# A decoder layer step on one core: the high parts of the last eight split weight tiles move to GpSimd, their low parts to VectorE

**Profile.** How to read it: one execution, slowest core, us unless ns; L and a number is a source line. 1 busy time by engine, 2 the same in 40 slices (tenths; PEclk the granted TensorE clock), 3 DMA queues, 4 the chain that set the end, 5 groups by cost and what they waited for, 6 DMA issues and landing times.

```text
span 279.8 us, 6165 instructions
## 1 busy us (share of the span) xinstructions
PE 270.1 (97%) x2147; PEld 236.5 (85%) x2147; DVE 188.1 (67%) x453; ACT 168.7 (60%) x387; POOL 84.5 (30%) x100
## 2 busy tenths in 40 slices
PE   7999999999999999999998999999999999999992
PEld 2789998998997887998776999999998976767892
DVE  4695886599844545946337877777867794927773
ACT  5884569532692323188987677797786663628621
POOL 4557604310302042243042875342450510000000
PEclk9999999999999999999999999999999999999998
DMA  6989796469899969504462117104008404040043
GB/s 227 326 267 241 171 252 126 146 196 270 216 310 265 291 215 288 185 0 153 150 220 93 37 40 225 42 0 152 0 20 294 162 0 150 2 150 0 21 179 121
DMA packets 29986, 43.39 MB, mean 155 GB/s; under 512 B 3027, under 2 KB 22483, under 8 KB 29956
## 3 DMA queue, kind: packets, MB, share of 16 engines
q1 hardware_dynamic: 26226, 29.76, 36.7%
q0 software_dynamic: 3728, 13.24, 15.2%
q10 hardware_dynamic: 2, 0.00, 0.0%
HBM read 39.59 MB, written 3.41 MB: 154 GB/s over the span
## 4 chain that ended last, share of the span: by engine, by line
PE 74%; ACT 10%; DVE 5%; DMA 5%; issue 2%; SPq 1%; DVEq 0%; ACTq 0%
PE Z L1494 12%; PE Z L1499 12%; PE Z L1495 12%; PE T L1411 4%; PE O L1635 4%; DMA w_raw<-in_w_in 4%; PE S L1536 3%; PE Z L1449 2%; PE S L1449 2%; PE S L1450 2%; PE Z L1451 2%; PE S L1451 2%; PE Z L1450 2%; PE O L1571 2%; ACT w_hi L815 2%
## 5 line engine op out<-in xcount | busy, mean ns | idle before, releaser
L1494 PE MATMUL Z<-act_hi,w_hi 128*128 128x288 f32 (+1 forms) x344 | 89.7, 294 | 0.4 <-ACT zvs L892 0.3
L1495 PE MATMUL Z<-act_lo,w_hi 128*128 128x288 f32 (+1 forms) x344 | 88.2, 288 | 0.0
L1494 PEld LDWEIGHTS Z<-act_hi,w_hi 128*128 128x128 f32 x344 | 64.8, 188 | 2.6 <-issue 1.6
L1495 PEld LDWEIGHTS Z<-act_lo,w_hi 128*128 128x128 f32 x344 | 64.9, 189 | 0.0
L708 POOL TENSOR_TENSOR w_lo<-w_raw,w_hi 128x1024 fp32r<-128x1024 f32 x16 | 38.3, 2396 | 57.6 <-ACT w_hi L815 57.6
L1499 PE MATMUL Z<-act_hi,w_lo 128*128 128x256 f32 (+1 forms) x336 | 48.9, 288 | 0.0
L1499 PEld LDWEIGHTS Z<-act_hi,w_lo 128*128 128x128 f32 x336 | 44.9, 188 | 0.0
L815 ACT ACTIVATE w_hi<-w_raw 128x1024 fp32r<-128x1024 f32 x32 | 33.5, 1051 | 15.4 <-DMA w_raw<-in_w_out 10.1
L1059 DVE TENSOR_TENSOR w_lo<-w_raw,w_hi 128x1024 fp32r<-128x1024 f32 x15 | 18.1, 1211 | 16.2 <-ACT w_hi L815 16.2
L965 ACT ACTIVATE probs<-S,nmax 128x128 f32<-128x128 f32 (+3 forms) x32 | 16.6, 523 | 14.4 <-DVE nmax L1285 14.3
L1172 DVE STREAM_TRANSPOSE kT<-k_ring 128x1024 f32<-128x1024 f32 x16 | 19.8, 1236 | 0.4 <-PE S L1536 0.3
(11 more groups left out here) (274 smaller groups left out, 561.4 us busy)
## 6 DMA issues: line engine op xcount, KB each, us to landing
w_raw<-in_w_in POOLq DMA_DIRECT2D x10, 1024.0 KB, 7.2
k_ring<-in_cache_k SPq DMA_DIRECT2D x64, 128.0 KB, 4.3
v_ring<-in_cache_v SPq DMA_DIRECT2D x64, 128.0 KB, 3.4
w_raw<-in_w_out SPq DMA_DIRECT2D x8, 512.0 KB, 4.4
x_sb<-in_x_prompt SPq DMA_DIRECT2D x4, 512.0 KB, 5.5
x_res<-in_x_prompt SPq DMA_DIRECT2D x4, 512.0 KB, 5.3
out<-y_sb SPq DMA_DIRECT2D x8, 256.0 KB, 2.0
w_raw<-in_w_in SPq DMA_DIRECT2D x2, 512.0 KB, 7.5
```

What stands on the lines that cost most here:

```text
L1494: mm(out, wh[:, k, :], act_hi[:, k, cols], start=(k == 0), stop=False)
L1495: mm(out, wh[:, k, :], act_lo[:, k, cols], start=False, stop=False)
```

**Old kernel.**

- median of 3 runs: 280.58 us (280.38 to 280.93)
- profiled execution: 281.49 us, span 279.8 us
- PE busy: 270.1 us (97%)
- VectorE (DVE) busy: 188.1 us (67%)
- ScalarE (ACT) busy: 168.7 us (60%)
- GpSimd (POOL) busy: 84.5 us (30%)
- in the stretch 170 to 200 us: PE, DVE, ACT, POOL: 30.0, 23.4, 23.7, 13.0 us
- granted TensorE clock in that stretch: 1.00

**Reference program.**

```python
def hybrid_layer(x, attend, g_pre, w_in, g_sgu, w_sp, b_sp, w_out, g_post):
    h = rms_norm(x, g_pre)
    z = h @ w_in                                 # 1024 -> 3072 columns
    q, k, v, ga, u, vs, gg = jnp.split(z, [...], axis=-1)
    att = attend(q, k, v)                        # block-sparse causal attention
    gm, v_rows = gmlp_branch(u, vs, g_sgu, w_sp, b_sp)
    mix = jnp.concatenate([att * jax.nn.silu(ga), gm * jax.nn.silu(gg)], axis=-1)
    y = x + rms_norm(mix @ w_out, g_post)
    return y, k, v, v_rows
```

**Patch.** For tiles 17 to 23 and for number 24, the first chunk of the output weights, the rounded copy that ScalarE made is now made by GpSimd, and the subtraction that GpSimd made is now made by VectorE. VectorE does it inside the step of the gate's elementwise work (ZE) of half 0 of the tile before, behind the maxima, the reciprocals and the low part of the probabilities of that half, and ahead of the gate's product and the attention sum. Tiles 13 to 16 keep ScalarE and GpSimd. GpSimd's own loads of later weight tiles now wait for VectorE's subtraction of tiles 17 and 19.

```diff
--- before.py
+++ after.py
@@ -194,7 +194,12 @@
 
 def lo_by(n):
 
-    return "pool" if n in (0, 1, 2, 5, 6) or 13 <= n <= NT else "dve"
+    return "pool" if n in (0, 1, 2, 5, 6) or 13 <= n <= 16 else "dve"
+
+
+def hi_by_pool(n):
+
+    return 17 <= n <= NT
 
 
 def next_split(n, half):
@@ -708,6 +713,12 @@
                 nc.gpsimd.tensor_tensor(w_split_tile(False, n), w_tile(n), w_split_tile(True, n).bitcast(fp32), ALU.subtract)\
                     .then_inc(w_split["pool"], 1)
 
+            def split_hi(n):
+
+                w_slot_free(pool, n)
+                pool.wait_ge((w_in_p if w_by_pool(n) else w_in_s)[n // 2 % 2], w_load_count(n))
+                nc.gpsimd.tensor_copy(w_split_tile(True, n), w_tile(n)).then_inc(w_hi_done, 1)
+
             def load_w_in(m):
 
                 for n in (2 * m - 4, 2 * m - 3):
@@ -751,6 +762,8 @@
                     n = next_split(*s[1:])
                     if lo_by(n) == "pool":
                         split_lo(n)
+                    if hi_by_pool(n):
+                        split_hi(n)
                     if n % 2 and n + 3 < NT:
                         load_w_in((n + 3) // 2)
                 elif kind == "KVN":
@@ -854,7 +867,7 @@
                     n, half = s[1], s[2]
                     h = HALF_AT[n, half]
                     what, j, _ = ORDER[n]
-                    if next_split(n, half) is not None:
+                    if next_split(n, half) is not None and not hi_by_pool(next_split(n, half)):
                         split_hi(next_split(n, half))
                     cols = HALVES[half]
                     wide = cols.stop - cols.start
@@ -1096,8 +1109,9 @@
                         for later in (2, 3, 4):
                             x_norm(later)
                 elif kind == "Z":
-                    if next_split(*s[1:]) is not None and lo_by(next_split(*s[1:])) == "dve":
-                        split_lo(next_split(*s[1:]))
+                    m = next_split(*s[1:])
+                    if m is not None and lo_by(m) == "dve" and not hi_by_pool(m):
+                        split_lo(m)
                 elif kind == "ZE":
                     n, half = s[1], s[2]
                     h = HALF_AT[n, half]
@@ -1105,6 +1119,8 @@
                     cols = HALVES[half]
                     wide = cols.stop - cols.start
                     bank, half0 = z_bank(h), SEQ // 2
+                    if next_split(n, half) is not None and hi_by_pool(next_split(n, half)):
+                        split_lo(next_split(n, half))
                     if what in ("q", "k"):
                         cs = slice(half * half0, (half + 1) * half0)
                         for e in range(2):
```

**After the run.** Slower: a run takes 1.7% more time than it did.

The changed kernel takes 285.27 us (284.91 to 285.73, 4 runs) against 280.54 us (280.38 to 280.93, 4 runs): ratio 1.0167, 95% interval 1.0149 to 1.0186. It is 4.7 us slower.

The account below looks back on a forecast made before the run. TensorE was taken to bound the stretch from about 158 to 226 us; its waits at four units summed to 4.7 us, less about 1 us given back, for a forecast of 284.3 us, between 281.5 and 287.0 (slower 0.84).

Parts of the forecast that it names:

- first step: TensorE, about 158 to 226 us: busy without a gap, so relief gains only where TensorE was held; delays can cost time.
- The chain through the four-block units: VectorE's late maximum delays exponentials, scaling and transposes; no slack, so TensorE waits at four units, 4.7 us in sum.
- Its other terms: TensorE's waits at the four units of four key blocks: about 0.5, 1.7, 1.7 and 0.8 us.
- The relief: ScalarE's 1.05 us saved a tile, and a hold that overlaps another, should give back about 1 us.
- Where the subtraction stands: Low part ahead of VectorE's attention sum: one insertion swallowed for 0.6 us, the next for nothing; about 1.8 us delay in two tiles.
- The copy on GpSimd: High part's copy on GpSimd: estimated 1.2 to 2.4 us, between half and all of its subtraction; GpSimd has idle time.
- The other side: ScalarE's 1.05 us shortens the chain nearly as much as the insertion lengthens it: 279.8 us; chance of faster 0.06.

**Why the prediction was right, and where its sum was not.**

**The main cause.** The kernel became 4.7 us slower (280.54 to 285.27 us) because eight subtractions of 1.21 us were put into VectorE's queue ahead of the attention maxima and of the operations that give banks back to TensorE. TensorE is the bound there and had waited for nothing from 150 to 222 us; it now waits for VectorE and, through the maximum, the exponentials and the scaling, for ScalarE. With the subtractions back on GpSimd, and the copies there too, the kernel took 280.57 us. With only the subtractions moved, and the copies left on ScalarE, it took 286.36 us. With VectorE's work as in the changed kernel, but five products of 0.68 us moved from ahead of the maxima to behind them, it took 282.39 us. So taking work from ahead of the maxima, and of the copies that give a bank back, with none taken from VectorE, gives back 2.9 of the 4.7 us. (A half is one weight tile against one half of the tokens, numbered in order; the change acts from half 32 on. A bank is a buffer that TensorE writes into and another engine reads out before it can be written again.)

**Direction and size.** The prediction said 284.3 us, between 281.5 and 287.0, and slower; 285.27 us was measured. Its first step was that TensorE works without a gap in the stretch, so that relief of other engines can bring next to nothing and delay can cost. TensorE did work without a gap there, and delay did cost. The copies moved alone, with the subtractions left on GpSimd, made no measurable difference (ratio 0.9987, 0.9958 to 1.0016), but this is no proof that relief brings nothing: it won 0.94 us in half 33, ahead of the stretch, and 0.82 us were lost in half 42 because VectorE's product of 0.28 us took 1.06 us beside GpSimd's subtraction. These are two causes that happened to cancel.

**The chain through the four-block units.** The prediction held that a late maximum delays exponentials, scaling and transposes, and that TensorE has no slack for the units with four key blocks. This step was right. For unit 11, the scores ended at 190.47, the maximum started at 192.90, the scaling at 195.78 and the transposes at 196.57 after a wait of 0.74 us for it. The half with these transposes became 1.80 us longer; 1.7 had been forecast.

**Its other terms were mis-sized.** For the four such units 0.5, 1.7, 1.7 and 0.8 us were forecast, 4.7 us together. Measured by the starts of the halves on TensorE, the halves with their transposes lost 0.0, 0.44, 1.80 and 0.46 us, 2.7 us together. That a late maximum reaches TensorE was right each time: counted from the start of its own half, the maximum came 0.38 us earlier than before for the first unit, and 0.56, 1.82 and 0.46 us later for the others, and nearly the same was lost. What was too large is the delay of the maximum. For the second unit two insertions, less one wait of 0.6 us, were to make 1.8 us, as they did for the third. But TensorE had itself lost 0.25 and 0.68 us to VectorE in the two halves ahead of the second unit's scores, which by this reading is most of why the maximum came late by 0.56 us only.

**A step was missing.** VectorE also gives banks back to TensorE and finishes the attention sums that a value product waits for, and the prediction priced none of that. Transposes waited 0.66 us for a bank that VectorE copies out, and 0.66 us for the bank of its spatial sum; the two halves with these waits lost 0.68 and 0.92 us. Value products waited for attention sums: one half lost 0.25 us by that, and in half 33 the wait grew from 0.93 to 1.48 us, which cost 0.57 us against the kernel with the copies moved alone. That is 2.42 us together. Two of these waits answered to the order of VectorE's work: with the five products moved behind the maxima, the half of the copies lost 0.08 us instead of 0.68; with the subtraction behind the attention sum, half 33 was 0.53 us shorter than in the changed kernel and the 0.25 us were gone (the half between them lost 0.66 us more). The 0.92 us of the spatial sum were read from the trace alone.

**The relief.** About 1 us was forecast to come back from ScalarE's relief and from waits that overlap. The relief had that size: half 33 was 0.94 us shorter than before with the copies moved alone, and with the subtractions moved alone it was 1.17 us longer than in the changed kernel, 0.24 us of which are a fall of the clock, which leaves 0.93 us. The terms together are 2.70 us for the four units, 2.42 us for what was missing and 0.94 us off for the relief, which is the 4.2 us by which TensorE's same matmuls took longer (87.04 against 82.87 us). The too large terms and the missing step nearly cancelled. The total was near for partly wrong reasons.

**Where the subtraction stands.** The prediction said that 0.6 us of every other insertion is swallowed by VectorE's wait for ScalarE's copy ahead of the attention sum. The trace agrees: that wait, 0.60 us before, is gone. With the subtraction behind the sum instead, the wait was back at 0.61 us and the kernel took 288.06 us.

**The copy on GpSimd.** It was estimated at 1.2 to 2.4 us and takes 1.04 us, less than the estimate allowed, against 1.05 us on ScalarE; the subtraction takes 2.39 us there against 1.21 us on VectorE. The Trainium skill (GPSIMD Engine Reference, Engine selection) says that GpSimd is about twice as slow for elementwise work with two inputs and roughly at line rate with one. This trace agrees, with a ratio of 1.97 for the subtraction and a copy at ScalarE's speed.

**The other side.** The strongest way to a faster kernel was that ScalarE's 1.05 us a tile shortens the same chain. It shortened half 33 alone, by 0.93 to 0.94 us, and no later half. By the medians it was also about 1 us, the difference between 286.36 us with the copies on ScalarE and 285.27 us with them on GpSimd, but the ranges overlap slightly and part of the first is a fall of the clock in at least one execution. Where VectorE had no insertion it was worth 0.94 us, and the collision of VectorE's product with GpSimd's subtraction took 0.82 us back.

**What to carry to other kernels.**

Where one engine is the bound and others feed it in turns, read for each insertion what stands behind it in its queue up to the next result that the bound engine needs; an operation that is half as long on the other engine can still lose, if it moves from a queue with idle time to one whose every idle piece is an answer from elsewhere. Count all results that the engine gives back, banks too, not only the longest chain. Do not add up the delays of all insertions as they stand: each wait of the bound engine lets the engine that feeds it catch up. And where a run changes nothing in the total, look for a gain and a loss that cancel before calling the change free. If work must go there, put it where that engine waits for another anyway, as behind a maximum while the exponentials are made.

**What the hardware showed.**

A VectorE operation was long while a GpSimd operation ran that it shares no data with. With both parts on GpSimd, VectorE's 128x128 product took 1057 ns beside GpSimd's subtraction, against 284 ns in the kernel before, and ended 0.14 us behind it. Another, of 128x256, took 1.14 us beside a later subtraction and ended 0.28 us behind it, while the next of its kind, with GpSimd idle, took 0.41 us. That the one held up the other is read from these two places. It shows as a long operation and not as a wait, so it stands in no row of waits.

TensorE's granted clock fell to 0.50, the lower of its two levels (1.2 against 2.4 GHz), in two of the profiled executions, each time behind waits. With the subtraction behind the attention sum, TensorE was busy for 1.14 and 1.26 us of two stretches of 2 us, and in the next one the clock was 0.50. With only the subtractions moved, TensorE waited 1.49 us in half 33 and the clock fell as well. In the changed kernel it waited 1.48 us at the same place, and 1.49 us with the norm's products moved, and the clock stayed at 1.00 in both. First the run with only the subtractions moved, then the changed kernel (length, busy time of PE, PEld, DVE, ACT, POOL, the granted clock, DMA share and rate):

```profile
146.00:148.00 2.00, 1.81 (x11) 0.95 (x10) 1.97 (x6) 1.95 (x6) 0.00 (x0) 1.00 0.00 0
148.00:150.00 2.00, 0.52 (x4) 0.52 (x4) 1.90 (x7) 0.26 (x1) 0.91 (x1) 0.94 0.00 0
150.00:152.00 2.00, 2.00 (x11) 2.00 (x10) 1.48 (x4) 1.33 (x4) 1.59 (x2) 0.50 0.81 250
```

```profile
144.00:146.00 2.00, 2.00 (x22) 1.21 (x11) 1.75 (x6) 1.98 (x7) 0.00 (x0) 1.00 0.06 19
146.00:148.00 2.00, 0.52 (x5) 0.31 (x4) 1.90 (x6) 0.61 (x2) 0.91 (x1) 1.00 0.00 0
148.00:150.00 2.00, 2.00 (x18) 2.00 (x19) 1.67 (x4) 0.95 (x3) 1.28 (x1) 1.00 0.66 188
```

In the first of them the fall cost 0.24 us at the end of half 33 and made half 34 take 8.16 us instead of 6.85. The Trainium skill (TensorE: Matmul & The Clock Gate, What's actually happening) says that a gate ahead of the array sets its clock by how busy the array has been; the two falls agree, each behind stretches in which TensorE was idle in part. TensorE was busy for 1.81 of the 2 us ahead of the wait where the clock fell, and for 2.00 where it did not; whether that decides between two waits of nearly the same length is not shown here. So a chain that is a little too late can cost more than its own waits, and need not: of the 3.1 us by which that execution's span exceeds the changed kernel's (286.2 against 283.1 us), 1.55 us are this.
